# A block of transformer layers on one core: first output groups of three MLPs taken from un-normed x

## The chip, the cores and the metric

The kernel runs on one core of a Trainium2 chip and is written instruction by instruction: each engine has its own program, and engines wait for one another on semaphores. TensorE (PE) multiplies matrices, VectorE (DVE) and ScalarE (ACT) do elementwise work, GpSimd (POOL) sums squares, SyncE (SP) issues the loads of the weights. The metric is the time of one execution in microseconds (us) on the device; lower is better.

## The reference, cut to what matters

Three layers work on 256 latent and 256 context tokens of 1024 features: an even one, an odd one, and a third with a gated delta rule. Each ends in an MLP, ahead of which stands a norm with a shift and a scale that the conditioning gives:

```python
def rms_norm(x, g):
    y = xf * lax.rsqrt(jnp.mean(xf * xf, axis=-1, keepdims=True) + NORM_EPS)
    return (y * g)
def modulate(h, shift, scale):
    return h * (1 + scale) + shift
def squared_relu_mlp(h, w1, w2):
    return jnp.square(jax.nn.relu(h @ w1)) @ w2
...
x = x + g2 * squared_relu_mlp(modulate(rms_norm(x, norm_mlp[i]), sh2, sc2), mlp_w1[i], mlp_w2[i])
...
def swiglu(h, w_ffn_in, w_ffn_out):
    a, b = split_cols(h @ w_ffn_in, (D_FF_2, D_FF_2))
    return (jax.nn.silu(a) * b) @ w_ffn_out
```

mlp0 (even layer) works on latent and context (512 columns), mlp1 (odd layer) and the feed-forward (third layer) on the latent alone (256 columns).

## The kernel before, in words

Activations lie with features on the 128 partitions: x is 8 chunks of 128 features by 512 tokens. A linear layer makes its output in groups of 128 features, one PSUM bank each, over the 8 chunks of its input.

**Split products.** The large layers (`split_linear`, L566) split weight and activation into a high part of type fp32r and the rest (low), and take three products for each chunk: high x high, high x low, low x high (L579 to L581). A part is the weight of one group, 128 x 1024. ACT makes its high half (L1388), DVE its low half (L1895, `split_until`). Only three parts have room at a time (`PARTS`), and a part's place is free when the group that used it is closed. On both engines these splits stand at fixed places between the other work: DVE makes the low half for group i+1 when it starts on group i.

**Banks.** Groups take five main banks in turn (`open_group`, L489). Opening a group waits until the group that had the bank five groups before has been drained.

**The norm ahead of an MLP.** As each chunk of the residual comes out (`residual`, L1777), ACT squares it (L1312) and POOL adds the squares (L2407). PE then sums over the partitions with two matmuls by ones (`norm`, L651: L657 and L661), with a block of the adaLN projection (L636) between them in mlp0 and mlp1. ACT takes the root (L1318), DVE its reciprocal (L1753). `split_norm` then makes h chunk by chunk: DVE x times gain times root (L1909), ACT adds the shift and rounds to the high part (L1396), DVE makes the low part (L1916).

**The start of the MLP.** The first three groups (the lead) are opened together and take the chunks in turn as they come, then all others one by one. Where PE has to wait at these places it runs dummy matmuls of 256 columns on a bank about to be overwritten (`keep_busy`, L507): 13 and 4 in mlp0, 4, 8 and 4 in mlp1, 8 and 2 in the feed-forward.

**Behind the groups.** `mlp` on ACT (L1399) applies Relu or Silu (L1419) and makes the high part of the hidden activation (L1407); on DVE (L1924) it squares or multiplies (L1945) and makes the low part (L1930). It goes output by output, with the weight splits between.

**Weights.** Each block of weights is loaded into one of three slots in the order of `stream`; a block waits until the one three places before it has been used. The norm's adaLN block stands ahead of the MLP's first block.

Of the kernel before, what the change touches and what calls it, by code (L numbers as in the profile page):

```python
# [22 lines left out]
P = 128  # L23
# [21 lines left out]
PART = 8  # L45
# [5 lines left out]
STRIP = 32  # L51

# [127 lines left out]
def build(nc, dram, out):  # L180

    with ExitStack() as ctx:
# [93 lines left out]
        def split_tensor(name, *shape, at=None):  # L276
            n = int(np.prod(shape))
            if at is None:
# [14 lines left out]
                "ffn": sq.rearrange("p a b -> p (a b)").rearrange("p (a b) -> p a b", b=LAT)}  # L293
# [3 lines left out]
        for name, chunks, width in (("mlp0", 8, TOK), ("mlp1", 16, LAT), ("ffn", FF2 // P, LAT)):  # L297
            first = placed[0] + (0 if name == "ffn" else 3 * width)
            HID_END[name] = first + 2 * chunks * width
            HID[name] = [split_tensor(f"{name}_hidden_{part}", chunks, width, at=first + n * chunks * width)  # L300
                         for n, part in enumerate(("hi", "lo"))]
        gate_at = DC * TOK + 4 * LAT + (24 + 4 + 12 + 8) * LAT
# [6 lines left out]
                   for name, at in zip(TAIL, (8192, 9216, 7168))]  # L309
        HIDDEN_CHUNKS = {"mlp0": 8, "mlp1": 16, "ffn": FF2 // P}  # L310
# [170 lines left out]

        block = ctx.enter_context(nc.Block())
# [3 lines left out]
        def _(pe):  # L486
# [79 lines left out]
            def split_linear(name, blocks, hi, lo, width, tag, before=None, lead=False, after=None, idle=(0, 0), sides=False):  # L566

                rows, cols, _ = WEIGHTS[name]
                kc = rows // P
                m = 0  # L570
# [12 lines left out]
                for blk in blocks:  # L583
                    stream.append([name, blk, None])
                    first = m
                    if lead and m == 0:
                        opened_parts = []
                        for mi in range(PARTS):
                            q = len(parts)
                            parts.append([len(stream) - 1, mi * kc * P, kc * P, tag(mi)])  # L590
                            opened_parts.append((q, open_group(tag(mi))))
                        keep_busy(opened_parts[0][1], idle[0])
                        for k in range(kc - 2):
                            for mi, (q, b) in enumerate(opened_parts):
                                if k == 0:
                                    part_ready(q)
                                triple(b, q, 0, k, mi)
                        for mi, (q, b) in enumerate(opened_parts):
                            triple(b, q, 0, kc - 2, mi)
                            close(triple(b, q, 0, kc - 1, mi), tag(mi))  # L600
                        m = PARTS
                    for mi in range(m - first, cols // P):
                        t = tag(m)
                        b = open_group(t)
                        if lead and m == PARTS:
                            keep_busy(b, idle[1])
                        for k0 in range(0, kc, PART):
                            n = min(PART, kc - k0)
                            q = next_part((mi * kc + k0) * P, n * P, t)
                            for k in range(k0, k0 + n):  # L610
                                last = triple(b, q, k0, k, m)
                            if k0 + n < kc:
                                part_used(last)
                        close(last, t)
                        if after:
                            after(m)
                        m += 1
                    stream[-1][2] = len(parts)
# [32 lines left out]
            def norm(name, width, fill=True, idle=0):  # L651
# [9 lines left out]
                close(mm(b[:, 0:width], ones, sq[:, (DC - 1) % 2, 0:width], start=False, stop=True), t)  # L661

# [91 lines left out]
            def mlp(n, width, idle):  # L754
# [4 lines left out]
                def up(q):  # L759
                    split_linear(f"mlp_up{n}", [2 * q, 2 * q + 1], lambda k: h_hi[:, k, 0:width],  # L760
                                 lambda k: h_lo[:, k, 0:width], width, lambda m: (f"mlp_up{n}", 8 * q + m),
                                 (lambda k, m: pe.wait_ge(sem(f"mlp{n}_h"), k + 1) if m == 0 else None) if q == 0
                                 else None, lead=q == 0, idle=idle)
# [84 lines left out]
            norm("mlp0", TOK)  # L848
            mlp(0, TOK, (13, 4))
# [99 lines left out]
            norm("mlp1", LAT, idle=4)  # L949
            mlp(1, LAT, (8, 4))  # L950
# [262 lines left out]
            for n, name in enumerate(TAIL):  # L1213
# [3 lines left out]
            norm("ffn", LAT, False)  # L1217
            split_linear("ffn_in", range(11), lambda k: h_hi[:, k, 0:LAT], lambda k: h_lo[:, k, 0:LAT], LAT,
                         lambda m: ("ffn_in", m), lambda k, m: pe.wait_ge(sem("ffn_h"), k + 1) if m == 0 else None,
                         lead=True, idle=(8, 2))  # L1220
# [67 lines left out]
        def _(act):  # L1288
# [13 lines left out]
            def norm(name, width, chunk_ready, shift, presplit=0, late=0, behind=()):  # L1302

                A(warm[:, :], eps, ACT.Sqrt)
                for c in range(DC):
                    if c == 5 and presplit:
                        split_until(split[0] + presplit)
# [4 lines left out]
                    A(dst, x[:, c, 0:width], ACT.Square).then_inc(sem("norm_sq"), 1)  # L1312
                    if c in behind:
# [76 lines left out]
            def split_norm(name, width, n, at):  # L1390

                for c in range(DC):
                    for s in range(width // LAT):
# [3 lines left out]
                            .then_inc(sem(f"{name}_hi"), 1)  # L1397

            def mlp(name, width, func, end, step_of=None):  # L1399
# [9 lines left out]
                for j, (step, i) in enumerate(mlp_groups(name)):  # L1409
# [6 lines left out]
                    filled(act, tag)  # L1416
                    if i >= 3:
# [1195 lines left out]
```

## Time and profile before

| | us |
|---|---|
| median of 3 runs (1716.25 to 1718.52) | 1716.44 |
| the profiled execution | 1720.01 |
| its span | 1718.2 |
| PE busy | 1657.0 (96%) |
| DVE busy | 931.6 (54%) |
| ACT busy | 703.3 (41%) |
| POOL busy | 200.7 (12%) |

Matmuls are pipelined: the time from start to start of two rows, not a row's duration, is what one costs. A dummy matmul counts as busy. "idle before, releaser" in brackets is the time that the engine stood idle ahead of the row and what ended it. PEclk is the granted TensorE clock, 1.0 for 2.4 GHz and 0.5 for 1.2 GHz; its mean over the span is 0.993. The three places lie at 330 to 360 us (mlp0), 926 to 946 (mlp1) and 1511 to 1527 (feed-forward).

### The profile page before, as it was taken

How to read it: one execution, taken by the hardware profiler on the slowest of the kernel's cores; microseconds unless marked ns; L12 is line 12 of the kernel's file. 1: busy time of each engine (PE TensorE's matmuls, PEld its weight loads, DVE VectorE, ACT ScalarE, POOL GpSimd, SP SyncE). 2: the span in 40 equal slices, each digit the busy share in tenths (PEclk: the TensorE clock that was granted, in tenths of full speed). 3: DMA queues.
4: the chain of work that ended last, by engine and by line, in shares of the span. 5: the costliest groups of instructions: out<-in, count | busy, mean ns of one | idle time of the engine just before them, and what ended most of it. 6: DMA issues, size and time to landing. Idle time of an engine off the chain costs nothing.

```text
span 1718.2 us, 27933 instructions
## 1 busy us (share of the span) xinstructions
PE 1657.0 (96%) x11130; PEld 1328.1 (77%) x11130; DVE 931.6 (54%) x1673; ACT 703.3 (41%) x1292; POOL 200.7 (12%) x245
## 2 busy tenths in 40 slices
PE   4999999999999999989999999999999999999997
PEld 2776446788888888644478999988679899999997
DVE  3545744554344434345664676676668766465554
ACT  3333655342323223223463554455331465344443
POOL 1011433200000000105111000010023400200001
PEclk9999999999999999999999999999999999999999
DMA  9223991422122222343313545543221444445441
GB/s 404 98 104 150 412 357 61 147 98 97 68 95 84 98 98 98 138 175 126 147 47 147 197 153 192 196 151 147 98 99 52 149 148 164 175 153 196 166 166 62
DMA packets 21328, 254.10 MB, mean 148 GB/s; under 512 B 2256, under 2 KB 4560, under 8 KB 5584
## 3 DMA queue, kind: packets, MB, share of 16 engines
q1 hardware_dynamic: 18144, 242.51, 37.4%
q10 hardware_dynamic: 3056, 9.82, 1.5%
q8 instruction: 89, 1.46, 0.4%
q14 instruction: 39, 0.32, 0.1%
HBM read 251.26 MB, written 1.05 MB: 147 GB/s over the span
## 4 chain that ended last, share of the span: by engine, by line
PE 87%; DVE 5%; ACT 3%; DMA 2%; issue 2%; POOL 1%; DVEq 0%; POOLq 0%; ACTq 0%; SPq 0%
PE bank L579 18%; PE bank L581 18%; PE bank L580 18%; PE bank L531 11%; PE bank L636 4%; PE bank L715 3%; PE bank L741 2%; PE bank L1105 2%; PE bank L723 2%; DMA weights<-in_ada 2%; PE bank L1078 1%; DVE w_lo L1895 1%; PE bank L690 1%; ACT w_hi L1388 1%; PE bank L698 1%
## 5 line engine op out<-in xcount | busy, mean ns | idle before, releaser
L1388 ACT ACTIVATE w_hi<-weights 128x1024 fp32r<-128x1024 f32 (+2 forms) x286 | 288.9, 1012 | 240.6 <-PE bank L581 238.4
L1895 DVE TENSOR_TENSOR w_lo<-weights,w_hi 128x1024 fp32r<-128x1024 f32 (+2 forms) x286 | 331.9, 1168 | 80.1 <-ACT w_hi L1388 76.9
L579 PE MATMUL bank<-h_hi,w_hi 128*128 128x256 f32 (+1 forms) x1024 | 339.5, 332 | 10.5 <-DVE h_lo L1916 6.2
L581 PE MATMUL bank<-h_hi,w_lo 128*128 128x256 f32 (+1 forms) x1024 | 336.1, 328 | 0.0
L580 PE MATMUL bank<-h_lo,w_hi 128*128 128x256 f32 (+1 forms) x960 | 311.1, 324 | 0.0
L579 PEld LDWEIGHTS bank<-h_hi,w_hi 128*128 128x128 f32 x1024 | 193.5, 189 | 35.7 <-issue 13.9
L581 PEld LDWEIGHTS bank<-h_hi,w_lo 128*128 128x128 f32 x1024 | 193.5, 189 | 18.6
L580 PEld LDWEIGHTS bank<-h_lo,w_hi 128*128 128x128 f32 x960 | 181.5, 189 | 15.4
L579 PE MATMUL bank<-mlp_hidden_hi,w_hi 128*128 128x512 f32 (+1 forms) x512 | 173.5, 339 | 0.9 <-DVE w_lo L1895 0.6
L580 PE MATMUL bank<-mlp_hidden_lo,w_hi 128*128 128x512 f32 (+1 forms) x512 | 173.1, 338 | 0.0
L581 PE MATMUL bank<-mlp_hidden_hi,w_lo 128*128 128x512 f32 (+1 forms) x512 | 173.0, 338 | 0.0
L531 PE MATMUL bank<-slab,weights 128*128 128x256 f32 (+2 forms) x656 | 163.8, 402 | 0.9 <-ACT slab L1327 0.2
L2407 POOL TENSOR_TENSOR root<-root,sq 128x256 f32<-128x256 f32 (+1 forms) x48 | 49.5, 1030 | 929.8 <-ACT sq L1312 853.2
L531 PEld LDWEIGHTS bank<-slab,weights 128*128 128x128 f32 (+1 forms) x656 | 120.6, 186 | 42.3 <-issue 19.7
L1959 DVE SCALAR_TENSOR_TENSOR x<-bank,mod,x 128x256 f32<-128x256 f32 x104 | 47.4, 481 | 165.1 <-PE bank L581 165.0
L579 PEld LDWEIGHTS bank<-mlp_hidden_hi,w_hi 128*128 128x128 f32 x512 | 96.4, 188 | 13.0 <-issue 1.6
L581 PEld LDWEIGHTS bank<-mlp_hidden_hi,w_lo 128*128 128x128 f32 x512 | 96.4, 188 | 11.3
L580 PEld LDWEIGHTS bank<-mlp_hidden_lo,w_hi 128*128 128x128 f32 x512 | 96.4, 188 | 11.3
L1945 DVE TENSOR_TENSOR slab<-bank,slab 128x512 f32<-128x512 f32 (+1 forms) x64 | 35.7, 558 | 127.2 <-ACT slab L1419 127.2
L1419 ACT ACTIVATE slab<-bank 128x512 f32<-128x512 f32 (+1 forms) x64 | 31.4, 491 | 150.9 <-PE bank L581 150.9
L636 PE MATMUL bank<-weights,cond 128*32 128x512 f32 x576 | 71.0, 611 | 19.5 <-DMA weights<-in_ada 19.5
L1445 ACT ACTIVATE slab<-bank,stat 128x512 f32<-128x512 f32 (+1 forms) x96 | 59.2, 617 | 64.5 <-DVE stat L1853 41.3
(305 smaller groups left out, 2800.0 us busy)
## 6 DMA issues: line engine op xcount, KB each, us to landing
weights<-in_ada SPq DMA_DIRECT2D x36, 2048.0 KB, 9.5
weights<-in_mlp_up SPq DMA_DIRECT2D x16, 2048.0 KB, 7.7
weights<-in_mlp_down SPq DMA_DIRECT2D x16, 2048.0 KB, 7.6
weights<-in_ffn_in SPq DMA_DIRECT2D x11, 2048.0 KB, 7.6
weights<-in_in SPq DMA_DIRECT2D x8, 2048.0 KB, 7.6
weights<-in_gate SPq DMA_DIRECT2D x6, 2048.0 KB, 7.6
weights<-in_ffn_out SPq DMA_DIRECT2D x8, 1408.0 KB, 6.3
weights<-in_even_in SPq DMA_DIRECT2D x3, 2048.0 KB, 12.9
```

What stands on the lines that cost most here:

```text
L531: last = mm(b[rows, 0:width], lhsT(k), rhs(k), start=k == 0, stop=k == kc - 1)
L579: mm(out, wh, hi(k), start=k == 0, stop=False)
L580: mm(out, wh, lo(k), start=False, stop=False)
L581: return mm(out, wl, hi(k), start=False, stop=k == kc - 1)
L636: ins = mm(banks[ADA_BANK][strip, :], cond[:, n // 2, k, window], w[:, k, :], start=at == 0 and k < 4, stop=at == ADA_SIZES[batch] - 1 and ...
L715: close(mm(b[:, 0:u["n"]], u["q"], u["k"], start=True, stop=True), t)
L1388: A(split_part(w_hi, q), raw_part(q), ACT.Copy).then_inc(sem("w_hi_ready"), 1)
L1445: A(a["prob"][i % nprob][:, 0:u["n"]], bank(t)[:, 0:u["n"]], ACT.Exp, bias=stat[:, 1, i:i + 1], scale=a["scale"], accum_out=stat[:, 2, i:i ...
L1895: V.tensor_tensor(split_part(w_lo, q), raw_part(q), split_part(w_hi, q).bitcast(F32), ALU.subtract)\
L1945: V.tensor_tensor(relu[name][:, i % 3, 0:width], bank(tb)[:, 0:width], relu[name][:, i % 3, 0:width], ALU.mult).then_inc(free(tb), 1)
L1959: ins = V.scalar_tensor_tensor(out=x[:, i % 8, cols], in0=bank(t)[:, cols], scalar=mod[n][:, 40 + i % 8, s:s + 1], in1=x[:, i % 8, cols], ...
L2407: nc.gpsimd.tensor_tensor(sq_sum[:, cols], sq_sum[:, cols], sq[:, c % 2, cols], ALU.add)\
```

## The change: what it does

Because the root is the same for all features of a token, W(x·gain·root + shift) is root·W(x·gain) + W·shift. The first output groups (2 in mlp0, 4 in mlp1, 2 + 2 in the feed-forward) are now made from x·gain, before the root is known. Two columns beside the 256 tokens carry the shift (latent and context), so that one product also gives W·shift: 258 columns. mlp0 has two sides with different gains and takes them as two products of 258 columns in two banks.

- ACT makes the high part of x·gain behind each square, DVE the low part behind each residual. DVE makes the gains before the residual.
- PE runs the early groups behind the last group of the residual's layer; behind output 0 (in mlp0 its first side) come the two sums and the adaLN block. In `stream` the MLP's first block now stands ahead of that adaLN block.
- When the root is there, DVE copies W·shift out and multiplies the product by the root (`early_scale`); ACT adds W·shift and applies the function, and only that frees the bank (`early_activation`). In mlp0 the first output gets both ahead of `split_norm`; in mlp1 and the feed-forward the first two outputs get them at fixed steps inside `split_norm`; others in `mlp`.
- The lead now begins at the next output (2 or 4). Its first two groups take 2 or 3 chunks before the third joins. Weight splits for it stand between the steps. All dummy matmuls at these places are gone.

```diff
+            def early(name, weights, fill=True):
+                n, sides = len(stream), early_hi[name].shape[1] // DC
+                stream.append([weights, 0, None])
+                for m in range(EARLY_GROUPS[name]):
...
+                    part_ready(q)
+                    for s in range(sides):
+                        t = early_tag(weights, m, s, sides)
+                        b = open_group(t)
+                        for k in range(DC):
+                            if m == 0:
+                                pe.wait_ge(*early_count("ready", name, k * sides + s + 1))
...
+                            mm(b[:, 0:LAT + 2], wh, hi[:, c, 0:LAT + 2], start=k == 0, stop=False)
+                            mm(b[:, 0:LAT + 2], wh, lo[:, c, 0:LAT + 2], start=False, stop=False)
+                            ins = mm(b[:, 0:LAT + 2], wl, hi[:, c, 0:LAT + 2], start=False, stop=k == DC - 1)
+                        close(ins, t)
+                        if m == 0 and s == 0:
+                            norm(name, sides * LAT, fill)
...
+                    made = [(m, part_of(m, 0, kc), open_group(tag(m))) for m in range(start, start + PARTS)]
...
+                    for k in range(stagger):
+                        for m, q, b in made[:-1]:
+                            lead_triple(k, m, q, b)
+                    for k in range(stagger):
+                        lead_triple(k, *made[-1])
...
-            norm("mlp0", TOK)
-            mlp(0, TOK, (13, 4))
+            mlp(0, TOK, early("mlp0", "mlp_up0"), 2)
...
-            norm("mlp1", LAT, idle=4)
-            mlp(1, LAT, (8, 4))
+            mlp(1, LAT, early("mlp1", "mlp_up1"), 3)
...
-            norm("ffn", LAT, False)
+            begun = early("ffn", "ffn_in", False)
...
+            def early_parts(name, n, width, c):
+                for s in range(width // LAT):
+                    A(early_hi[name][:, s * DC + c, 0:LAT], x[:, c, s * LAT:(s + 1) * LAT], ACT.Copy,
+                      scale=gains[n][:, 8 + c, s:s + 1]).then_inc(sem("early_hi"), 1)
...
+            def early_activation(name, weights, i, func, width):
+                sides = width // LAT
+                act.wait_ge(*early_count("raw", name, 2 * (i + 1) * sides))
+                for s in range(sides):
+                    t = early_tag(weights, i, s, sides)
+                    a = relu[name][:, i % 3, s * LAT:(s + 1) * LAT]
+                    A(a, a, func, bias=stat[:, 0, 2 * i + s:2 * i + s + 1]).then_inc(free(t), 1)
...
+            def lat_steps(name, weights, func):
+                def step(c):
+                    if c == 1:
+                        split_until(split[0] + 1)
+                    if c == 2:
+                        early_activation(name, weights, 0, func, LAT)
+                        split_until(split[0] + 1)
+                    if c == 4:
+                        early_activation(name, weights, 1, func, LAT)
+                return step
...
+            def early_rest(name, n, width, c):
...
+                for s in range(sides):
+                    dve.wait_ge(*early_count("hi", name, c * sides + s + 1))
+                    V.scalar_tensor_tensor(out=early_lo[name][:, s * DC + c, 0:LAT], in0=x[:, c, s * LAT:(s + 1) * LAT],
+                                           scalar=gains[n][:, 8 + c, s:s + 1],
+                                           in1=early_hi[name][:, s * DC + c, 0:LAT].bitcast(F32),
+                                           op0=ALU.mult, op1=ALU.subtract).then_inc(sem("early_ready"), 1)
+            def early_scale(name, weights, i, width):
+                for s in range(sides):
+                    t = early_tag(weights, i, s, sides)
+                    filled(dve, t)
...
+                    V.tensor_copy(stat[:, 0, 2 * i + s:2 * i + s + 1], bank(t)[:, LAT + s:LAT + s + 1])\
+                        .then_inc(sem("early_raw"), 1)
+                    V.tensor_tensor(relu[name][:, i % 3, cols], bank(t)[:, 0:LAT], root[:, 0, cols], ALU.mult)\
+                        .then_inc(sem("early_raw"), 1)
...
+            def lat_steps(name, weights):
+                def step(c):
+                    if c == 1:
+                        split_until(split[0] + 1)
+                        early_scale(name, weights, 0, LAT)
+                    if c == 2:
+                        split_until(split[0] + 1)
+                    if c == 3:
+                        early_scale(name, weights, 1, LAT)
+                        split_until(split[0] + 1)
+                return step
```

The first `lat_steps` is ACT's, the second DVE's; `step(c)` is called at the end of chunk c's turn in `split_norm`.

## Rows read from the trace of the kernel before

**Rows 1.** The page: engines (busy, share, instructions), then loads (KB, us to landing).
```profile
PE 1657.0 (96%) x11130; PEld 1328.1 (77%) x11130; DVE 931.6 (54%) x1673; ACT 703.3 (41%) x1292; POOL 200.7 (12%) x245
...
weights<-in_ada SPq DMA_DIRECT2D x36, 2048.0 KB, 9.5
weights<-in_mlp_up SPq DMA_DIRECT2D x16, 2048.0 KB, 7.7
```

**Rows 2.** The chain that ended last, mlp0: start, us, what.
```profile
329.84 0.86 PE bank L657 x2
330.70 1.85 PE bank L636 x16
332.55 1.07 PE bank L661 x2
...
334.44 3.36 DVE root L1753
...
340.56 0.48 PE bank L579
```

**Rows 3.** PE timeline, mlp0: start, us, engine, line, operation, count, [idle before].
```profile
340.88 0.40 PE L580 MATMUL bank<-h_lo,w_hi 128*128 128x512 f32 x1
...
357.15 0.40 PE L581 MATMUL bank<-h_hi,w_lo 128*128 128x512 f32 x1
...
359.63 0.47 PE L579 MATMUL bank<-h_hi,w_hi 128*128 128x512 f32 x1 [0.35 <-DVE w_lo L1895]
```

**Rows 4.** PE timeline, mlp1.
```profile
925.73 1.89 PE L507 MATMUL bank<-shared 128*128 128x256 f32 x8
...
930.37 3.62 PE L507 MATMUL bank<-shared 128*128 128x256 f32 x16
934.63 0.36 PE L579 MATMUL bank<-h_hi,w_hi 128*128 128x256 f32 x1 [0.64 <-DVE h_lo L1916]
934.82 0.28 PE L580 MATMUL bank<-h_lo,w_hi 128*128 128x256 f32 x1
...
943.13 0.28 PE L581 MATMUL bank<-h_hi,w_lo 128*128 128x256 f32 x1
...
945.90 0.36 PE L579 MATMUL bank<-h_hi,w_hi 128*128 128x256 f32 x1 [0.76 <-DVE w_lo L1895]
```

**Rows 5.** PE timeline, feed-forward.
```profile
1512.22 0.70 PE L661 MATMUL bank<-sq,shared 128*128 128x256 f32 x2 [0.59 <-ACT sq L1312]
...
1517.01 0.36 PE L579 MATMUL bank<-h_hi,w_hi 128*128 128x256 f32 x1 [0.64 <-DVE h_lo L1916]
...
1527.14 0.36 PE L579 MATMUL bank<-h_hi,w_hi 128*128 128x256 f32 x1 [0.48 <-DVE w_lo L1895]
```

**Rows 6.** DVE timeline, mlp0: one chunk of split_norm, two sides of 256 columns.
```profile
342.28 0.88 DVE L1909 SCALAR_TENSOR_TENSOR sq<-x,gains,root 128x256 f32<-128x256 f32 x2
343.08 1.00 DVE L1916 SCALAR_TENSOR_TENSOR h_lo<-sq,mod,h_hi 128x256 fp32r<-128x256 f32 x2
```

**Rows 7.** SP timeline, mlp1: loads issued one behind the other (merged).
```profile
911.24 34.87 SPq L1265 DMA_DIRECT2D weights<-in_mlp_up  x4
```

**Rows 8.** DVE timeline, mlp1: the reciprocal and one weight split.
```profile
931.14 1.75 DVE L1753 RECIPROCAL root<-root 128x256 f32<-128x256 f32 x1 [4.65 <-ACT root L1318]
...
944.54 1.22 DVE L1895 TENSOR_TENSOR w_lo<-weights,w_hi 128x1024 fp32r<-128x1024 f32 x1
```

**Rows 9.** ACT timeline, mlp1: Relu of output 6 once its group closed.
```profile
957.71 0.39 ACT L1419 ACTIVATE slab<-bank 128x256 f32<-128x256 f32 x1 [1.24 <-PE bank L581]
```

**Rows 10.** ACT timeline, feed-forward: the load of Silu's table.
```profile
1522.54 1.28 ACT L1419 ACT_TABLE_LOAD   x1
```

**Rows 11.** PE timeline, start of the kernel.
```profile
40.47 0.77 PE L579 MATMUL bank<-h_hi,w_hi 128*128 128x512 f32 x1 [3.58 <-DVE h_lo L1916]
```

**Rows 12.** Stretches of PE: from:to, us, busy (matmuls), granted clock, DMA share, GB/s.
```profile
39.50:40.00 0.50, 0.00 (x0) 0.50 1.15 492
...
46.00:47.00 1.00, 1.00 (x5) 0.85 0.00 0
```

More of the change, by code:

```diff
@@ L564, in part_used, with split_linear @@
                 parts[-1][3] = used[0]
-            def split_linear(name, blocks, hi, lo, width, tag, before=None, lead=False, after=None, idle=(0, 0), sides=False):
+            def split_linear(name, blocks, hi, lo, width, tag, before=None, lead=False, after=None, idle=(0, 0), sides=False,
+                             begun=None, start=0, stagger=0):
                 rows, cols, _ = WEIGHTS[name]
-                kc = rows // P
-                m = 0
+                kc, per = rows // P, cols // P
+                entries = {} if begun is None else {0: begun}
                 def triple(b, q, k0, k, m):
@@ L581, in triple @@
                     return mm(out, wl, hi(k), start=False, stop=k == kc - 1)
[L583 to L618, printed above, removed]
@@ new lines, in split_linear, with lead_triple @@
+                first = start
+                if lead:
+                    made = [(m, part_of(m, 0, kc), open_group(tag(m))) for m in range(start, start + PARTS)]
+                    keep_busy(made[0][2], idle[0])
+                    ready = set()
+                    def lead_triple(k, m, q, b):
+                        if q not in ready:
+                            ready.add(q)
+                            part_ready(q)
+                        return triple(b, q, 0, k, m)
+                    for k in range(stagger):
[3 more added lines that the diff above has]
+                        lead_triple(k, *made[-1])
+                    for k in range(stagger, kc - 2):
+                        for m, q, b in made:
+                            lead_triple(k, m, q, b)
+                    for m, q, b in made:
+                        lead_triple(kc - 2, m, q, b)
+                        close(lead_triple(kc - 1, m, q, b), tag(m))
+                    first = start + PARTS
@@ new lines, in split_linear @@
+                for m in range(first, len(blocks) * per):
+                    t = tag(m)
+                    b = open_group(t)
+                    if lead and m == first:
+                        keep_busy(b, idle[1])
+                    for k0 in range(0, kc, PART):
+                        n = min(PART, kc - k0)
+                        q = part_of(m, k0, n)
+                        part_ready(q)
+                        for k in range(k0, k0 + n):
+                            last = triple(b, q, k0, k, m)
+                        if k0 + n < kc:
+                            part_used(last)
+                    close(last, t)
+                    if after:
+                        after(m)
@@ L1543, in _ @@
                 .then_inc(free(("ctx2", "ss")), 1)
-            norm("mlp1", LAT, lambda e, c: drained(e, ("odd_out", c)), None, PARTS)
-            split_norm("mlp1", LAT, 1, 24)
+            norm("mlp1", LAT, lambda e, c: drained(e, ("odd_out", c)), None, PARTS, late=1, early=1)
+            def lat_steps(name, weights, func):
[9 more added lines that the diff above has]
+            split_until(split[0] + 1)
+            split_norm("mlp1", LAT, 1, 24, lat_steps("mlp1", "mlp_up1", ACT.Relu))
             def ctx2_step(j):
@@ L1707, in _ @@
                     split_until(min(parts_before("dn_out"), PART_END[(name, c)] + PARTS))
-            norm("ffn", LAT, lambda e, c: drained(e, ("o2", c)), None, PARTS)
-            split_norm("ffn", LAT, 2, 24)
-            mlp("ffn", LAT, ACT.Silu, parts_before("ffn_out"))
+            norm("ffn", LAT, lambda e, c: drained(e, ("o2", c)), None, PARTS, late=1, early=2)
+            split_until(split[0] + 1)
+            split_norm("ffn", LAT, 2, 24, lat_steps("ffn", "ffn_in", ACT.Silu))
+            mlp("ffn", LAT, ACT.Silu, parts_before("ffn_out"), ahead=2)
             norm("final", LAT, lambda e, c: drained(e, ("ffn_out", c)), None)
@@ L1780, in residual @@
                     ins.then_inc(free(t), 1)
+                if early:
+                    early_rest(early, n, width, DC - 1)
             def group_inverse(name, g):
```

173 lines of the change are left out of this document (135 added, 38 removed).

## The prediction

> **What bounds the kernel now.** I read the page first: TensorE (PE) is busy in 96% of the span, so time is won only where PE waits or does no useful work [rows 1]. The profiled execution took 1720.0 us (span 1718.2 and 1.8 around it), the median of the runs is 1716.44; the sum is formed as a difference inside the profiled execution and added to the median.
>
> Then the chain of waits and the PE timeline at the three places that the change touches. In each of them the reader is to see two holes, partly filled with dummy matmuls on line 507.
> - mlp0: the last matmul of even_out ends at 329.84; sums of squares and an adaLN block take 0.86 + 1.85 + 1.07 us; then PE waits for the root, its reciprocal and the first chunk of h until 340.56 (hole 6.9 us). Three leading groups follow, and 2.3 us are lost before the fourth starts at 359.63 [rows 2, 3].
> - mlp1: dummies for 1.7 us behind odd_out, 4.1 us from 930.5 to 934.63, and 2.65 us ahead of 945.90 [rows 4].
> - feed-forward: 0.6 us ahead of the second sum, 4.1 us from its end to 1517.0, 1.5 us ahead of 1527.14 [rows 5].
>
> Together 23.9 us: the most that the change can give.
>
> **The change, part by part.**
>
> *Unit prices.* In mlp1's lead the 2nd to the 72nd matmul start 8.31 us apart: 0.119 us each at 256 columns; in mlp0's lead 16.27 us: 0.232 at 512 [rows 3, 4]. The early groups use 258 columns, which no row shows; their price lies between these two, and for 288 matmuls the upper end would be 33 us more. I take 0.120, as 258 is nearest to 256. mlp0's first two groups become 96 halves instead of 48 whole ones: 11.5 for 11.1 us, +0.4.
>
> *Preparing x times gain.* Per chunk ACT gets one more 256-column copy (two in mlp0) and DVE one more subtraction, about 0.45 and 0.5 us each (nearest rows 0.44 and 0.50 [rows 6]). A chunk of residual comes every 5.5 us in mlp0 and every 3.4 us elsewhere, so I cost seven of the eight chunks at nothing. After the last chunk square, copy and subtraction take about 2.5 us (1.8 at 256), while PE works on the first seven chunks, 21 x 0.12 = 2.5 us. Cost 0; without that cover up to 2.5 us per place.
>
> *Weight queue.* The up block is now loaded ahead of the norm's adaLN block. The latter goes out at 911.24, where an mlp_up load stood, and needs 9.5 us; it is read at 929. Block 1 of mlp1, still sent at 925.9, is read at about 934.5 and needs 7.7 [rows 1, 7]. Cost 0, with 1 us to spare; a late landing would shift what follows by as much.
>
> *The norm's latency.* PE has now four 256-column groups (mlp1, ffn: 96 x 0.119 = 11.4 us) or two wide ones (mlp0: 11.5) to do. So the first hole goes. What is late next has to be read in the order of the program, and it is not h.
>
> *mlp1: a bank.* PE has five main banks. The early part opens five groups (four outputs and the sum of squares), so the three groups of the lead reuse the banks of output 0, of the sum and of output 1. All three are opened before the first matmul of the lead, and output 1's bank is freed only by ACT's early activation 1, which stands behind chunk 4 of split_norm. PE gets to the lead at 925.9 + 11.4 + 2.7 = 940.0. The sums stand behind output 0 and end at 925.9 + 2.9 + 2.7 = 931.5; root and reciprocal end 2.4 us behind that, as now: 934.0 [rows 4, 8]. Then DVE has, in order: four weight splits at 1.13 start to start (single 1.22), two early scales at 0.64 (estimate: a tiny copy of 0.2 and a product of 0.44), and the pieces of chunks 0 to 4 that come before (3.9 us; 0.44 and 0.50 each); then ACT's high part and activation, 0.85. Sum 4.5 + 1.3 + 3.9 + 0.85 = 10.5, so 944.5. **PE stands 4.5 us, now without dummies.** The lead ends at 944.5 + 8.6 = 953.1. By then DVE still owes squares, scales and low parts of the four early outputs, and the split for output 7 stands behind outputs 4 and 5. DVE is through chunk 7 at 947.5 and has 9.3 us ahead of it (squares 4 x 0.4, scales 2 x 0.64, low parts 5 x 0.45, two products 0.9, waits for ACT about 2.1, the split 1.2): PE goes on at 957.0. Before, output 6 closed at 957.6 [rows 9], which is where output 7 began. Stage: -0.6 us.
>
> *Feed-forward: the same bank.* PE at the lead: 1511.2 + 11.4 + 0.9 = 1523.5. The sums end at 1511.2 + 2.9 + 0.9 = 1515.0; ACT is 0.1 late with a weight split; reciprocal to 1517.5, plus the same 10.5: 1528.0; PE stands 4.5 us. Lead to 1536.6; the next split follows group 4's close as now, 1.5 us behind the lead: 1538.1. Before: 1527.14 + 4 x 2.87 = 1538.6. Stage: -0.5. The Silu table load (1.28 us [rows 10]) moves from behind split_norm into it; it stands beside DVE work of equal length, cost 0, else 1.3.
> A page bears on this: the Trainium skill ("ScalarE: Activation LUTs", What ACT_TABLE_LOAD costs) says that a switch of set also costs a drain, some 1.4 us on top of the 1.28. By it this stage would come out 1.3 us later. The page's own load agrees with the row; no drain can be told from it.
>
> *mlp0: DVE's backlog.* Here the lead needs only output 0's bank, in time. The sums end at 329.8 + 2.9 + 3.8 = 336.5, root (0.7) and reciprocal (3.36 [rows 2]) at 340.7; a split and the early scale of two halves (2.4) and the first chunk bring h's chunk 0 to 345.9, PE arriving at 345.0. Chunks come every 1.84 us (0.88 + 1.00 with their gaps [rows 6]) with one more split between, the last at 359.0; the lead ends at 363.3. But the split for output 5 stands in DVE's program behind outputs 0 to 3: squares and products 4 x 0.65, the second scale 1.25, low parts 3 x 0.65, waits for ACT some 1.6: 7.4 us from 359.0, plus 1.22: PE goes on at 367.7, **4.4 us idle**. Before, output 5 began at 359.63 + 2 x 5.57 = 370.8. Stage: -3.1.
>
> *The clock.* Sum so far -4.2 us. The dummies are gone, and three idle stretches of 4.4 to 4.5 us have come in. At the start of the trace PE has 3.58 us of idle from 36.89 on; the granted clock fell to half (1.2 GHz) at 39.5, 2.6 us into it, and was back only at about 46.2, 6.7 us later [rows 11, 12]. With 2.6 of 4.4 idle gone, 1.8 of these 6.7 us still lie in the idle; 4.9 remain at half clock, and lose 2.4 us. Range per stretch: 0 to 3.3 (6.7 halved). I take 2.4, three times. In mlp1 some of it would replace DVE's backlog: lead end 955.5, and the split then follows as now by 2.75: 958.3, so +0.7 for the stage instead of +1.8. Stages: mlp0 -0.7, mlp1 +0.7, ffn +1.9. **Sum +1.9 us, 1718.3.**
> The Trainium skill ("TensorE: Matmul & The Clock Gate", Why this matters for your kernels) tells to leave PE no idle gaps between bursts of matmuls, as the clock then goes back to half. By it all three stretches pay, and the sum is the one above instead of -4.2; rows 11 and 12 agree.
>
> **Rivals.**
> 1. *The clock holds.* For it: there is one instance of a fall only. Against it: that stretch was shorter than any of the three. -4.2 us: 1712.2.
> 2. *Slower: the clock falls wherever the dummies stood.* Behind mlp1's lead a fourth stretch of 2.75 us is bare too, just past the 2.6 us at which it fell; if that is enough, it decides; and each stay at half is counted whole, 3.3. mlp0 -3.1 + 3.3 = +0.2; ffn -0.5 + 3.3 = +2.8; mlp1's lead then ends at 956.4, output 7 begins at 959.1 (+1.5) and pays 3.3 more, +4.8. Sum +7.8: 1724.2.
> 3. *The change does what it is for.* If DVE and ACT are quicker than my chains (or the bank free earlier), the leads start when PE gets there: output 5 of mlp0 at 345.0 + 16.7 + 2.3 = 364.0 (-6.8), output 7 of mlp1 at 940.0 + 8.6 + 2.7 = 951.3 (-6.3), ffn's at 1523.5 + 8.6 + 1.5 = 1533.6 (-5.0): -18, 1698.3; half of it, 1707.4. For it: PE has 11.4 us of work where the hole was 4 to 7. Against: the bank and DVE's order.
> 4. *258 columns run at the price of 512:* +33 us, 1749. Against: the time goes with the columns in both rows.
>
> **How the numbers follow.** About 0.2% (3.4 us) can be told from no change. Forecast (the clock pays in part or whole, sum -3 to +3.4) 0.42; rival 1 0.20; rival 2 0.26; rival 3, in whole or half, 0.10; rival 4 0.02. My chains can be off by some 2 us in sum; rival 1 lies just past the bound, so 0.12 of it counts as faster and 0.08 as the same. Faster 0.12 + 0.10 = 0.22; same 0.42 + 0.08 = 0.50; slower 0.26 + 0.02 = 0.28. The range takes in rivals 1 and 2 with that error, and leaves out most of rival 3 and rival 4: 1709 to 1726.
>
> **What would show it.** In the changed trace: no line 507 at the three places; early matmuls directly behind the last residual product, 0.12 us apart (else rival 4); PE's wait ahead of the leads of mlp1 and ffn ended by ACT's early activation, not by h_lo; in mlp0 a wait for w_lo ahead of output 5; granted clock of 0.5 behind each. It is wrong if the leads of mlp1 and ffn start within 1 us of the end of the early groups, or if the clock stays full after a 4 us wait.

## The result, and the profile after

The changed kernel takes **1724.97 us** (median of 11 runs, 1719.96 to 1729.03); the kernel before takes 1716.25 (11 runs, 1714.63 to 1719.05). The ratio is 1.0047, 95% interval 1.0037 to 1.0058: slower by 8.7 us, past the 0.2% that can be told from no change. The time lies inside the stated range, near its upper end, but the likeliest case (no change, 1718.3) did not come; rival 2 (1724.2) had the size, by a partly different road. The profiled execution took 1725.08 us, span 1723.3.

The page of the changed kernel, engines (beside [rows 1]). PE is as full as before, and the early part's work shows on DVE (931.6 to 957.5) and ACT (703.3 to 717.8):

```profile
PE 1646.9 (96%) x11092; PEld 1318.5 (77%) x11092; DVE 957.5 (56%) x1731; ACT 717.8 (42%) x1330; POOL 199.9 (12%) x245
```

**Where the time went.** Six rows that every trace has cut it into stages: the last product of even_out with the low part, ACT's root for mix1, for ctx2 and for mix2, DVE's last sum ahead of o2, and ACT's last root. (even_out, odd_out and o2 are the products whose residual the three MLPs start from; mix1 and mix2 are the norms behind mlp0 and mlp1; ctx2 is the norm of a second context, whose root ACT takes in the middle of odd_out.) The trace of before that the prediction used was 3.6 us above its median, so the kernel before was profiled again (e5, 1716.32 us).

| stage (us) | before, first | before, again (e5) | changed | changed less e5 |
|---|---|---|---|---|
| to even_out's end | 329.2 | 328.2 | 328.8 | +0.6 |
| mlp0 | 374.7 | 374.7 | 373.1 | -1.6 |
| attention of the odd layer | 208.2 | 206.1 | 205.7 | -0.4 |
| odd_out's end and mlp1 | 216.1 | 216.1 | 223.8 | **+7.7** |
| third layer up to o2 | 355.9 | 355.3 | 356.7 | +1.4 |
| o2 and feed-forward | 225.4 | 225.4 | 226.5 | +1.1 |
| rest | 8.7 | 8.7 | 8.7 | 0 |

The three stages of the change are the same to 0.1 us in both traces of before. Most of the 2.1 us in the odd layer's attention goes with the clock: in the first trace it was at half from 838.2 to 841.6 us, where at most 1.7 are lost, and in e5's at 1.00 from 830 to 850. The stage up to o2 lies between 353.2 and 358.3 in the twelve traces of this case, so its 1.4 cannot be told from that spread.

PE's timeline, changed kernel (start, us, engine, line, operation, count, [idle before, releaser]; lines 601, 719, 720, 721 and 2048 are the first split product, the three early ones and DVE's weight split):

```profile
329.28 0.28 PE L719 MATMUL bank<-mlp_early_hi,w_hi 128*128 128x258 f32 x1
...
366.09 0.77 PE L601 MATMUL bank<-h_hi,w_hi 128*128 128x512 f32 x1 [3.48 <-DVE w_lo L2048]
...
924.10 0.39 PE L719 MATMUL bank<-mlp_early_hi,w_hi 128*128 128x258 f32 x1 [0.93 <-DVE mlp_early_lo L1895]
...
926.03 0.58 PE L719 MATMUL bank<-mlp_early_hi,w_hi 128*128 128x258 f32 x1 [1.30 <-DVE mlp_early_lo L1895]
...
927.79 0.58 PE L719 MATMUL bank<-mlp_early_hi,w_hi 128*128 128x258 f32 x1 [0.75 <-DVE mlp_early_lo L1895]
...
933.42 0.28 PE L720 MATMUL bank<-mlp_early_lo,w_hi 128*128 128x258 f32 x1
...
941.89 0.28 PE L721 MATMUL bank<-mlp_early_hi,w_lo 128*128 128x258 f32 x1
...
946.13 0.55 PE L601 MATMUL bank<-h_hi,w_hi 128*128 128x256 f32 x1 [3.96 <-DVE h_lo L2069]
...
959.15 0.36 PE L601 MATMUL bank<-h_hi,w_hi 128*128 128x256 f32 x1 [2.80 <-DVE w_lo L2048]
...
1532.21 0.55 PE L601 MATMUL bank<-h_hi,w_hi 128*128 128x256 f32 x1 [4.50 <-DVE h_lo L2069]
...
1544.29 0.36 PE L601 MATMUL bank<-h_hi,w_hi 128*128 128x256 f32 x1 [1.34 <-DVE w_lo L2048]
```

The holes of [rows 3 to 5] have moved: none ahead of mlp0's lead any more, one ahead of output 5; in mlp1 and the feed-forward one ahead of the lead and one behind it. Three waits in mlp1's first early output are new, 3.0 us together. No row here waits for a load. The granted clock beside it (answers to [rows 12]; from:to, us, busy and count of each engine, PEclk, DMA share, GB/s) tells what the waits cost again behind them:

```profile
365.00:368.00 3.00, 1.91 (x5) 1.56 (x6) 2.96 (x4) 1.70 (x3) 0.00 (x0) 0.62 0.00 0
368.00:372.00 4.00, 4.00 (x17) 3.21 (x16) 0.41 (x1) 0.00 (x0) 0.00 (x0) 0.86 0.00 0
...
925.00:930.00 5.00, 3.22 (x12) 2.06 (x16) 1.53 (x3) 2.16 (x4) 0.69 (x1) 0.55 0.60 257
930.00:935.00 5.00, 5.00 (x33) 2.58 (x26) 0.99 (x1) 0.47 (x1) 0.00 (x0) 0.77 0.00 0
...
945.00:950.00 5.00, 3.87 (x20) 3.90 (x21) 4.53 (x12) 2.85 (x6) 0.00 (x0) 0.66 0.70 298
...
958.00:963.00 5.00, 3.85 (x20) 3.88 (x21) 2.90 (x4) 1.65 (x4) 0.00 (x0) 0.66 0.61 197
...
1529.00:1537.00 8.00, 4.79 (x24) 4.82 (x25) 7.12 (x15) 3.65 (x8) 0.00 (x0) 0.57 0.03 10
```

The shortfall of PEclk times the length of a stretch, less what of it lies in idle, is the most that can be lost. 925 to 935: 5 x 0.45 + 5 x 0.23 = 3.4, of which some 0.6 in idle, so at most 2.8. The other four can be had directly, from the same products in a trace where the clock held, start to start: 1.4 in mlp0 and 1.5 in mlp1's lead (against e3), 1.5 behind that lead and 1.8 in the feed-forward (against e4). So mlp1's +7.7 is 3.0 of waits and up to 5.8 of clock, which leaves -1.1; the feed-forward's +1.1 is 1.8 of clock, which leaves -0.7.

In mlp0 something else took 1.3 us. From 480 to 680 us, without a wait and at a granted clock of 1.00, PE made 859 products of 512 columns in the changed kernel and 862 in e1 (three take 0.700 us and 0.697; the changed kernel's row, then e1's):

```profile
480.00:680.00 200.00, 200.00 (x859) 160.87 (x858) 80.36 (x108) 54.28 (x68) 0.00 (x0) 1.00 0.26 95
...
480.00:680.00 200.00, 200.00 (x862) 162.16 (x862) 80.62 (x108) 54.49 (x68) 0.00 (x0) 1.00 0.26 95
```

Over the 1400 products behind the fall this adds up to 1.3 us, product by product against e3. e2's trace is as slow (859), the ten others are not (862 or 863), so this belongs to the execution and not to the change; its cause is open. Where the clock held and the products kept their usual pace (e3, e4), mlp0's stage took 370.4: 4.3 us less than before, where this trace has 1.6.

Why the low parts come late, on DVE and then on ACT (mlp1; the reciprocal answers to [rows 8], the last two ACT rows, the feed-forward's table load and the activation behind it, to [rows 10]):

```profile
908.31 0.18 DVE L1891 TENSOR_TENSOR mlp_early_lo<-mod,mlp_early_hi 128x16 fp32r<-128x16 f32 x1 [11.44 <-ACT mlp_early_hi L1375]
...
909.49 0.48 DVE L1928 SCALAR_TENSOR_TENSOR x<-bank,mod,x 128x256 f32<-128x256 f32 x1
...
921.39 0.48 DVE L1928 SCALAR_TENSOR_TENSOR x<-bank,mod,x 128x256 f32<-128x256 f32 x1
...
927.25 0.48 DVE L1895 SCALAR_TENSOR_TENSOR mlp_early_lo<-x,gains,mlp_early_hi 128x256 fp32r<-128x256 f32 x1 [0.88 <-ACT mlp_early_hi L1368]
...
934.00 1.75 DVE L1869 RECIPROCAL root<-root 128x256 f32<-128x256 f32 x1 [6.27 <-ACT root L1407]
```

```profile
907.61 0.47 ACT L1644 ACTIVATE root<-bank,shared 128x256 f32<-128x256 f32 x1 [9.51 <-PE bank L1009]
...
945.43 0.49 ACT L1385 ACTIVATE slab<-slab,stat 128x256 f32<-128x256 f32 x1
...
1526.66 1.28 ACT L1385 ACT_TABLE_LOAD   x1
1527.95 0.51 ACT L1385 ACTIVATE slab<-slab,stat 128x256 f32<-128x256 f32 x1
```

DVE stands 11.44 us at the low part of the shift. Behind it in its program is the residual of chunk 1 (909.49), whose product PE had long made: before, residual adds came every 3.45 us as PE went on. The shift's high part is queued on ACT behind ctx2's root, and that waits 9.51 us for a sum which PE makes only behind odd_out's output 3. So the adds of chunks 1 to 3, due from 900 to 907 (e2 has them there), come at 909.49 to 913.35, those of chunks 5 to 7 queue behind the weight splits from 921.39 on, and chunk 7's low part comes at 927.25, where PE wanted it near 923.5.

### The profile page after: what moved, and what is told of

Its sections match the earlier page's. It is cut to its first block, busy times and chain, and to the rows that moved or that the text cites. A ratio compares the mean times of both kernels' runs of the same rounds, so it can differ in the third digit from the quotient of the medians.

```text
span 1723.3 us, 27958 instructions
## 1 busy us (share of the span) xinstructions
PE 1646.9 (96%) x11092; PEld 1318.5 (77%) x11092; DVE 957.5 (56%) x1731; ACT 717.8 (42%) x1330; POOL 199.9 (12%) x245
## 4 chain that ended last, share of the span: by engine, by line
PE 83%; DVE 7%; ACT 4%; issue 2%; DMA 2%; POOL 1%; DVEq 0%; POOLq 0%; ACTq 0%; SPq 0%
PE bank L601 17%; PE bank L602 17%; PE bank L603 17%; PE bank L552 10%; PE bank L674 4%; PE bank L779 3%; PE bank L805 2%; PE bank L1168 2%; PE bank L787 2%; DMA weights<-in_ada 2%; DVE w_lo L2048 2%; PE bank L1141 1%; ACT w_hi L1477 1%; PE bank L754 1%; PE bank L762 1%
## 5 line engine op out<-in xcount | busy, mean ns | idle before, releaser
L601 PE MATMUL bank<-h_hi,w_hi 128*128 128x256 f32 (+1 forms) x944 | 318.5, 337 | 23.7 <-DVE h_lo L2069 12.0
L603 PE MATMUL bank<-h_hi,w_lo 128*128 128x256 f32 (+1 forms) x944 | 314.5, 333 | 0.0
L602 PE MATMUL bank<-h_lo,w_hi 128*128 128x256 f32 (+1 forms) x880 | 289.6, 329 | 0.0
L601 PEld LDWEIGHTS bank<-h_hi,w_hi 128*128 128x128 f32 x944 | 181.0, 192 | 48.4 <-issue 28.0
L603 PEld LDWEIGHTS bank<-h_hi,w_lo 128*128 128x128 f32 x944 | 181.0, 192 | 18.3
L602 PEld LDWEIGHTS bank<-h_lo,w_hi 128*128 128x128 f32 x880 | 169.3, 192 | 15.0
L1514 ACT ACTIVATE slab<-bank 128x256 f32<-128x256 f32 (+1 forms) x78 | 36.3, 465 | 169.5 <-PE bank L603 169.5
```

Source lines behind the costliest of these rows:

```text
L601: mm(out, wh, hi(k), start=k == 0, stop=False)
L602: mm(out, wh, lo(k), start=False, stop=False)
L603: return mm(out, wl, hi(k), start=False, stop=k == kc - 1)
L1514: ins = A(relu[name][:, i % 3, 0:width], bank(tag)[:, 0:width], func)
```

## The experiments

Ratios are to the kernel before, with their 95% interval; the changed kernel is 1.0047. The kernel before was timed again beside each set: 1716.71 beside e1 to e4, 1716.95 beside e6 to e8, 1717.53 beside e9 and e10. A stage's time is that of one profiled execution, which in e2 took 3.4 us more than the median and in e4 and e7 2.6 and 2.8 less; the others lie within 1.4 of it.

| | us, median | ratio | mlp0 | mlp1 | ffn |
|---|---|---|---|---|---|
| changed kernel | 1724.97 | 1.0047 (1.0037 to 1.0058) | 373.1 | 223.8 | 226.5 |
| e1 mlp0 alone | 1715.73 | 0.9997 (0.9987 to 1.0007) | 373.2 | 216.1 | 225.4 |
| e2 low parts late | 1719.03 | 1.0012 (1.0003 to 1.0021) | 373.1 | 218.7 | 227.0 |
| e3 activation sooner | 1719.48 | 1.0021 (1.0006 to 1.0037) | 370.4 | 223.4 | 224.9 |
| e4 dummies | 1715.95 | 0.9989 (0.9980 to 0.9998) | 370.4 | 220.0 | 224.7 |
| e6 splits sooner | 1718.30 | 1.0014 (1.0001 to 1.0027) | 368.7 | 221.1 | 228.0 |
| e7 all four | 1704.99 | 0.9940 (0.9926 to 0.9954) | 368.7 | 213.2 | 223.0 |
| e8 and third bank late | 1704.53 | 0.9942 (0.9924 to 0.9960) | 368.6 | 213.2 | 222.5 |
| e9 before, splits sooner | 1712.46 | 0.9972 (0.9961 to 0.9982) | 372.8 | 214.3 | 225.4 |
| e10 orders, no dummies | 1705.62 | 0.9928 (0.9914 to 0.9943) | 368.7 | 213.2 | 224.9 |

**e1: mlp0 alone.** `EARLY` is 0 for mlp1 and the feed-forward, which go as before, with their dummies.

> Only the first MLP starts from un-normed x; the second MLP and the feed-forward are those of the kernel before. Theory (the stages add up: -4.3 us in the first MLP, read where the second begins; +8.6 in the second; +1.9 in the feed-forward): 1716.4 - 4.3 = 1712.1 us, 1711 to 1713.5, faster than both. Rival (part of the first MLP's gain was lent by a later stage, by the place of the adaLN block or by an earlier load): 1714.5 to 1717.

The stages mlp1 and feed-forward are those of before, as theory says (216.1 and 225.4), but the time is the rival's, for another reason: the -4.3 had been read against the first trace of before, and 2.1 of it belonged to the attention stage of that one trace (208.2; the eleven others 205.5 to 206.8). mlp0's own gain is 1.5 us here: behind the same wait of 3.48 the clock stood at half from 365.4 to 372.2, which cost 2.8 (start to start against e3).

**e2: low parts later.** DVE's program in odd_out (cut; below `if c == 5 ...`, which was `if c == 6 ...`, stands the reciprocal of ctx2's root):

```diff
+                    odd = early == "mlp1"
+                    for late in {5: range(5), 7: (5, 6)}.get(c, ()) if odd else ():
+                        early_rest(early, n, width, late)
+                    if c == 5 and name == "odd_out":
...
-                    if c == 6 and name == "odd_out":
...
-                    if early and c:
+                    if early and c and not odd:
```

> DVE's low parts of x times gain come later in odd_out: chunks 0 to 4 ahead of the weight splits of chunk 5, chunks 5 and 6 ahead of chunk 7, so that no residual add waits for ACT's root of ctx2; the reciprocal of ctx2 moves ahead of the splits. Theory (the second MLP loses because the residual adds stand in DVE's queue behind the low part of chunk 0): the low part of chunk 7 comes by 923.5 (927.25 in the changed kernel), PE's three waits of 3.0 us in the first early output go, the clock does not fall there, the adaLN block takes 1.9 us instead of 3.25: -4.5 us together, 1720.4, 1719 to 1721.5. Rival (ACT's or POOL's squares are what is late, DVE only waits with them): low part of chunk 7 still after 926, less than 1 us, 1724 to 1725.

PE and two stretches of it in e2:

```profile
924.70 0.39 PE L719 MATMUL bank<-mlp_early_hi,w_hi 128*128 128x258 f32 x1 [0.39 <-DVE mlp_early_lo L1895]
```

```profile
925.00:930.00 5.00, 5.00 (x39) 3.18 (x38) 1.22 (x1) 1.53 (x2) 0.00 (x0) 1.00 0.74 311
...
938.00:947.00 9.00, 6.11 (x32) 6.14 (x32) 7.77 (x20) 4.15 (x10) 0.00 (x0) 0.62 0.60 255
```

The low part of chunk 7 comes at 924.15 for 927.25. One wait of 0.39 is left of three, the clock holds from 925 to 938, the stage is 5.1 us shorter. Theory holds: ACT and POOL were not what held the early output up. (The reciprocal was moved along; its 1.74 us ahead of chunk 6 were not tried by themselves.) The fall ahead of the lead is still there.

**e3: activation sooner.** In ACT's step, `if c == 4` becomes `if c == 3` for `early_activation(..., 1, ...)`.

> ACT applies the activation of early output 1 behind chunk 3 of the normed input instead of chunk 4, in the second MLP and in the feed-forward; nothing else moves. Theory (the third bank of the lead is that of output 1, and PE's lead waits for this activation): the activation ends near 944.2 instead of 945.9 and the lead begins with it, 1.2 to 1.7 us earlier, in the feed-forward as well; with a shorter stay at the low clock -2 to -4 us, 1721 to 1723. Rival (the lead waits for the normed input's low part, which the wait is put down to in the profile): both leads begin where they did, within 0.3 us, and the time is 1724 to 1725.5.

```profile
364.95 0.47 PE L601 MATMUL bank<-h_hi,w_hi 128*128 128x512 f32 x1 [3.47 <-DVE w_lo L2048]
...
940.53 0.49 ACT L1385 ACTIVATE slab<-slab,stat 128x256 f32<-128x256 f32 x1
...
941.23 0.36 PE L601 MATMUL bank<-h_hi,w_hi 128*128 128x256 f32 x1 [2.15 <-issue]
...
954.37 0.55 PE L601 MATMUL bank<-h_hi,w_hi 128*128 128x256 f32 x1 [4.37 <-DVE w_lo L2048]
...
1526.58 0.36 PE L601 MATMUL bank<-h_hi,w_hi 128*128 128x256 f32 x1 [2.69 <-issue]
```

```profile
365.00:368.00 3.00, 3.00 (x13) 2.47 (x14) 2.23 (x3) 0.56 (x1) 0.00 (x0) 1.00 0.00 0
...
938.00:950.00 12.00, 9.85 (x81) 9.47 (x80) 10.03 (x25) 6.00 (x13) 0.00 (x0) 1.00 0.62 266
```

Both leads come 1.81 us sooner (3.96 to 2.15, 4.50 to 2.69), and the profile now names no h_lo, though nothing of h was moved. In mlp1 the lead starts 0.21 us behind the end of activation 1 both times (945.43 + 0.49 in the changed kernel, 940.53 + 0.49 here): output 1's bank held it, and "h_lo" was only the last semaphore of several. But in mlp1 the wait behind the lead grew by 1.57 (2.80 to 4.37), the clock fell there (0.57 from 953 to 961), and the stage won 0.4; the feed-forward won 1.6. The rest of the 5.5 us is not the edit's: 2.7 lie in mlp0, where nothing was changed and the wait of 3.47 us left the clock at 1.00, and 1.1 ahead of it. The twelve runs of e3 lie between 1716.04 and 1728.15.

**e4: dummies.** `keep_busy` in the lead's first bank, ahead of opening the other two (8 in mlp1, 9 in the feed-forward), and behind the leads (7, 5, 2).

> Dummy matmuls into the lead's first bank, behind its opening and ahead of the opening of the other two: 8 in the second MLP, 9 in the feed-forward; behind the lead, 7 in the first MLP, 5 in the second, 2 in the feed-forward. Theory (the waits themselves are set by ACT and DVE and stay, but the clock falls in them): the granted clock stays at 1.0 in the four stretches; back come about 1.5 us in the first MLP, 1.7 and 1.9 in the second, 2.5 in the feed-forward, together 6 to 7.5: 1717.5 to 1719. Rival (what is gained by the clock is lost in the next wait, because DVE's splits and not PE set the output behind the lead): -2 to -3, 1722 to 1723.

```profile
941.73 0.36 PE L601 MATMUL bank<-h_hi,w_hi 128*128 128x256 f32 x1 [0.40 <-issue]
```

```profile
340.00:375.00 35.00, 34.19 (x162) 27.80 (x161) 27.82 (x56) 18.21 (x34) 0.00 (x0) 1.00 0.30 121
...
924.00:928.00 4.00, 3.86 (x17) 1.38 (x21) 0.08 (x1) 1.06 (x1) 0.00 (x0) 0.57 0.11 45
928.00:965.00 37.00, 35.62 (x273) 33.46 (x266) 28.20 (x54) 20.05 (x37) 0.00 (x0) 1.00 0.45 171
1510.00:1540.00 30.00, 28.71 (x221) 27.61 (x220) 22.27 (x39) 16.23 (x26) 0.00 (x0) 1.00 0.45 167
```

In the stretches shown the clock holds where dummies stand and falls where none do (924 to 928). 9 us come back for 6 to 7.5 expected; of the 2.7 by which the traces differ in mlp0, 1.3 are the slower products of the changed kernel's. With the clock held up by dummies the change costs nothing and wins almost nothing (0.1%).

**e5: the kernel before again**, for its trace (in the table of stages).

> The kernel before itself, for a second trace. The profiled execution shown was 1720.01 us, 3.6 above the median of its runs. Theory (part of what the stages seemed to gain in the changed kernel is chance in that one trace): the stage from the first MLP's end to ctx2's root takes 206 us, as in the five traces since, not 208.2; the first MLP's stage stays at 374 to 375 and the second's at 216. Rival (the early part itself shortens the attention stage): 208 again.

206.1: the 208.2 was a matter of one trace, as theory had it.

**e6: splits sooner.** DVE, in `mlp`: `PART_END[tb] + PARTS - 1` becomes `PART_END[tb] + PARTS - (name == "ffn" or i >= 8)`.

> DVE makes the low part of the next weights one output sooner in the first up block of both MLPs, ahead of the square of the output before it. Theory (behind the lead PE waits for that low part because DVE's program has squares and products of the early outputs ahead of it): in the first MLP the low part for output 5 begins near 363.2 instead of 364.7 and the wait of 3.48 us falls to about 1.9; in the second that for output 7 comes 1.1 us sooner and 2.80 falls to about 1.7; with shorter waits the clock falls less: -2.5 to -5 us, 1720 to 1722.5. Rival (ACT's high part is what is late, or the slot comes free later): both waits within 0.4 us of what they were, 1724 to 1725.5.

```profile
364.49 0.47 PE L601 MATMUL bank<-h_hi,w_hi 128*128 128x512 f32 x1 [1.75 <-DVE w_lo L2048]
...
954.08 0.36 PE L601 MATMUL bank<-h_hi,w_hi 128*128 128x256 f32 x1 [1.66 <-DVE w_lo L2048]
```

3.48 falls to 1.75 and 2.80 to 1.66, by DVE's order alone; behind both waits the clock held. 6.7 us in all, more than the range expected: mlp0's stage gained 4.4, which is 1.7 of wait, 1.4 of clock and the 1.3 of the changed kernel's slower products. Ahead of the leads of mlp1 and the feed-forward (waits of 3.95 and 4.48) the clock still fell.

**e7: all four; e8: the third bank later.** e7 joins e2, e3, e6 and fewer dummies (4 and 5 ahead of the leads; 4, 6 and 2 behind). e8 also opens the third group only when the first two have done their first chunks (1 dummy ahead; 4, 9 and 5 behind).

> Together: the low parts of x times gain late in odd_out, ACT's activation 1 behind chunk 3, DVE's splits one output sooner, and dummies in what waits are left (ahead of the lead 4 in the second MLP and 5 in the feed-forward; behind it 4, 6 and 2). Theory (the losses add: the kernel with the dummies alone at 1716.0, less 4.5 us of the first early output in the second MLP, less 1.6 ahead of each of the two leads, less 1.5 and 1.1 behind them): 1706 to 1710. Rival (what is saved ahead of the lead comes back behind it, as in the second MLP of the kernel with the sooner activation, where the wait behind the lead grew from 2.80 to 4.37): 1710.5 to 1713.

> As the kernel before it in this list, but the lead opens its third bank only when the first chunks of the first two outputs are done; one dummy ahead of the lead, 9 and 5 behind it in the second MLP and the feed-forward. Theory (only output 1's bank held the lead): both leads begin when PE gets there, within 0.6 us, and no wait is left for the bank. If DVE then had nothing behind the lead, 2 us more in each, 1703 to 1707; rival (DVE's work on the early outputs sets the output behind the lead, whenever the lead began): that output begins where it did within 0.7 us, the wait ahead of the lead has moved behind it, and the time is within 1.5 us of the other.

mlp1 in e7, then in e8:

```profile
931.12 1.89 PE L528 MATMUL bank<-shared 128*128 128x256 f32 x8
933.34 0.36 PE L601 MATMUL bank<-h_hi,w_hi 128*128 128x256 f32 x1 [0.33 <-issue]
...
945.43 0.36 PE L601 MATMUL bank<-h_hi,w_hi 128*128 128x256 f32 x1 [0.72 <-DVE w_lo L2054]
```

```profile
932.04 0.59 PE L528 MATMUL bank<-shared 128*128 128x256 f32 x2
...
941.28 4.15 PE L528 MATMUL bank<-shared 128*128 128x256 f32 x18
946.36 0.36 PE L601 MATMUL bank<-h_hi,w_hi 128*128 128x256 f32 x1 [0.93 <-DVE w_lo L2057]
```

e7 is 12 us faster than before and 20 faster than the change as given. In e8 the lead starts at once, yet output 7 begins 43.1 us behind ctx2's root (903.3), as in e7 (43.1 behind 902.4): the wait went behind the lead, as the rival said. In both runs the row names DVE's w_lo: DVE's work on the early outputs has become the limit there.

**e9: the kernel before with e6's order**, and 1 and 2 dummies behind the leads for 4 and 4.

> The kernel before, with DVE's weight splits one output sooner in the first up block of both MLPs, and so fewer dummies behind the leads (1 for 4 in the first MLP, 2 for 4 in the second). It asks how much of the 12 us of the repaired kernel the kernel before could have had without an early start. Theory (most of it belongs to the early start, which the repairs set free): the split behind the lead comes 1.6 us sooner in the first MLP and about 1 in the second, -2 to -3 us, 1713.5 to 1715, and the repaired kernel keeps some 9 us on it. Rival (the repairs alone do it): 1705 to 1709.

1712.46: more than expected (the stages give 1.9 and 1.8; the rest is not accounted for), and far from 1705. Of the 12 us of e7, about 5 were to be had without any early start; some 7 are left for it.

**e10: orders without dummies.**

> The repaired kernel without any dummy: low parts of x times gain late in odd_out, activation 1 behind chunk 3, splits one output sooner. Dummies alone brought 1725.0 to 1716.0, the orders and dummies together 1705.0. Theory (both are needed, and add): the orders alone bring 9 to 11 us, 1714 to 1716.5, the clock still falls in the feed-forward and in at least one of the second MLP's waits. Rival (with the waits cut to 1.7 to 2.7 us the clock holds by itself and the dummies are worth little): 1706 to 1710.

```profile
363.39 0.47 PE L601 MATMUL bank<-h_hi,w_hi 128*128 128x512 f32 x1 [1.76 <-DVE w_lo L2051]
...
933.06 0.36 PE L601 MATMUL bank<-h_hi,w_hi 128*128 128x256 f32 x1 [2.16 <-issue]
...
1511.17 0.55 PE L601 MATMUL bank<-h_hi,w_hi 128*128 128x256 f32 x1 [2.69 <-issue]
```

```profile
363.00:367.00 4.00, 3.61 (x16) 2.99 (x17) 3.92 (x7) 2.72 (x4) 0.00 (x0) 1.00 0.00 0
...
933.00:938.00 5.00, 4.94 (x29) 4.97 (x30) 4.68 (x13) 2.03 (x4) 0.00 (x0) 0.66 0.85 364
...
1510.00:1515.00 5.00, 3.83 (x20) 3.86 (x21) 4.66 (x9) 2.88 (x7) 0.00 (x0) 0.66 0.02 7
```

1705.62, the rival's time: the orders do it, and e7's dummies add nothing that can be measured. The clock still falls ahead of two leads, by 1.7 us each (less what is idle), but behind the lead of mlp1 DVE is late anyway: stage 213.2 with and without dummies. Only the feed-forward shows them (224.9 against 223.0).

## Why the prediction was right or wrong

The forecast missed the size: +1.9 for +8.7. The time lies inside the stated range and at rival 2's 1724.2, and that agreement is partly luck: by stage rival 2 has +0.2, +4.8 and +2.8 where the trace has -1.6, +7.7 and +1.1, and it knows nothing of the waits in mlp1's first early output. By the steps as they were put:

- *Unit prices*: right. 933.42 to 941.89, the 2nd to the 72nd of 258 columns: 8.47 / 70 = 0.121 us. Rival 4 falls.
- *Preparing x times gain, cost 0*: **the step that failed.** It holds in mlp0 and in the feed-forward, where no early matmul waits. In mlp1 it cost 3.0 us of waits and up to 2.8 of clock behind them; e2 got 5.1 back. I had bounded it at 2.5 by the last chunk's own latency and had not asked what is queued behind the moved instruction: DVE's residual of chunk 1 stands behind a low part that waits for ACT, and ACT stands at ctx2's root. Without those 5.8 us the difference of the spans (8.8) would have been 3, and 1.3 of that are mlp0's slower products.
- *Weight queue, cost 0*: right, no wait for a load in the three stages.
- *mlp1: a bank* and *feed-forward: the same bank*: right, 3.96 and 4.50 for 4.5 and 4.5; e3 shows the mechanism, against the releaser that the profile names. Without the clock, and without the early waits of mlp1, the stages come out at -1.1 and -0.7 for -0.6 and -0.5. The wait behind mlp1's lead was 2.80 for 3.9, in DVE's order as said (e6).
- *The Silu load, cost 0*: the feed-forward's wait is 0.54 us longer than mlp1's, so part of its 1.28 may have come through. The drain that the Trainium skill ("ScalarE: Activation LUTs", What ACT_TABLE_LOAD costs) puts on top of the load does not show: the load ends at 1526.66 + 1.28 and the activation starts at 1527.95.
- *mlp0: DVE's backlog*: right, 3.48 for 4.4, ended by w_lo; e6 shortens it by DVE's order alone. With the clock held the stage gave 4.3 (e3, e4) for the 3.1 forecast; 0.9 of the difference is this shorter wait.
- *The clock, 2.4 three times*: the mechanism was right, but the clock fell in five places, not three: 1.4, 2.8, 1.5, 1.5 and 1.8, some 9 in all for 7.2. The fourth place of rival 2 (behind mlp1's lead) was one; the wait in the early output was in no case. In mlp0 it did not fall in every trace (e3). And the one fall that the price was read from does not always come: in e4 the same wait of 3.58 us at the start of the kernel left the clock at 1.00 from 36 to 48.
- *Rival 1* falls: the clock went down in all three places, and with the clock held up by dummies (e4) the time is 1715.95, not 1712.2. *Rival 3* came true in two thirds (-12 of -18) once DVE's and ACT's orders were mended (e7, e10), 5 of which e9 has without an early start. The bank and DVE's order, named against it, did stand against it, and DVE's order in odd_out did too.

e1 lost 2.8 us to the clock in mlp0 and the changed kernel 1.4, and both end that stage at 373.1 to 373.2: the 1.3 of slower products even it out. Open are why the products were slower in two traces of twelve, and why the same wait brings the clock down in one trace and not in another.

## What to carry to other kernels

An instruction that is moved ahead in an in-order engine brings its own wait along: read what stands behind it there, and what the engine it waits for is doing at that time, in each place where the code is used: of three places here, one had a foreign wait in it. Work that fills one hole only uncovers the next limit (a bank's release, another engine's backlog), so the order of the small operations has to be redone with it; here that was worth 20 us, more than twice what the change had lost. And a stage read from one trace against another needs a second trace of the same kernel before its 2 us are believed: a fall of the clock elsewhere, or products 0.4% slower for 300 us, are of that size.

## What the hardware showed unexpectedly

Equal idle stretches of PE do not always bring the clock down. After 3.47 to 3.48 us in mlp0 it fell in three traces (changed, e1, e2) and stayed in one (e3); one fall lasted 3.4 us (changed), another 6.8 (e1). After 2.15 us ahead of mlp1's lead it stayed (e3), after 2.16 it fell (e10); after 2.69 to 2.80 it fell in all four cases looked at (e3, e10, and mlp1's and e2's wait behind the lead); after 1.66 to 1.76 it stayed each time (e6, e10). It also fell in the second of three waits of 0.93, 1.30 and 0.75 us close together, with matmuls between. Run times of the changed kernel spread over 9 us, those of e10, with all its waits shorter, over 2 in six runs; that the falls make the spread is not shown, as the kernel before spreads over 8.8 us beside e9 and e10.

The price of a product is not fixed by the granted clock alone: at 1.00 throughout, three products of 512 columns took 0.700 us in two traces and 0.697 in the ten others.
